# A hybrid decoder step: the last gathered-expert slots of tile 0 dealt out by other weights

## The diff under test

```diff
-W_IN, W_PQ, W_HEADS, W_PROMPT, W_INDEX, W_MID = 1, 2, 4, 5, 4, {"m": 4, "d": 2}
+W_IN, W_PQ, W_HEADS, W_PROMPT, W_INDEX, W_MID = 1, {1: 0, 2: 2}, 4, 5, 4, {"m": 4, "d": 2}
...
-FRONT = 5 * W_IN + 4 * W_HEADS + 8 * W_PQ + 16 * CHOOSE
-
-SHARES = [18 * CHOOSE, FRONT + 12 + 9 * W_PROMPT, FRONT - 8 * CHOOSE + 3 * W_INDEX + 2 * STEPS * sum(W_MID.values())]
+FRONT = 5 * W_IN + 4 * W_HEADS + 16 * CHOOSE
+
+SHARES = [18 * CHOOSE, FRONT + 8 * W_PQ[1] + 12 + 9 * W_PROMPT, FRONT + 8 * W_PQ[2] - 8 * CHOOSE + 3 * W_INDEX + 2 * STEPS * sum(W_MID.values())]
...
-                        share(W_PQ)
+                        share(W_PQ.get(t, 0))
```

## What the kernel has to compute

```
def chunk(xc):
    q = (xc @ w_pq).reshape(c, PEER_HEADS, 2, PEER_HALF)
    s = jnp.einsum('chpd,hpkd->chpk', q, sub_keys).astype(jnp.float32)
    sv, si = lax.top_k(s, PEER_TOPK)
    cand = (sv[:, :, 0, :, None] + sv[:, :, 1, None, :]).reshape(c, PEER_HEADS, -1)
    ...
    cv, ci = lax.top_k(cand, PEER_TOPK)
    eid = jnp.take_along_axis(cid, ci, axis=-1)
    gate = jax.nn.softmax(cv, axis=-1)
    act = jax.nn.gelu(jnp.einsum('chkd,cd->chk', u_emb[eid], xc), approximate=False)
    return jnp.einsum('chk,chkd->cd', (gate * act.astype(jnp.float32)).astype(xc.dtype), v_emb[eid])
```

## Where the time went without the edit

| | before |
|---|---|
| median of 3 runs | 998.35 us |
| profiled execution | 999.13 us, its span 997.3 us |
| TensorE busy | 727.0 us (73%) |
| VectorE busy | 690.2 us (69%) |
| ScalarE busy | 403.4 us (40%) |
| GpSimd busy | 611.1 us (61%) |
| moved by DMA | 377.54 MB, mean 379 GB/s |

### One profiled run, no edit

The page is one execution under the profiler, slowest core; times in us unless marked ns, Lnnn a source line. Parts: engine busy times, 40 slices in busy tenths (PEclk is TensorE's granted clock), DMA queues, the critical chain, the costliest instruction groups (busy, mean ns, idle before and its releaser), DMA issues.

```text
span 997.3 us, 13902 instructions
## 1 busy us (share of the span) xinstructions
PE 727.0 (73%) x4241; PEld 367.1 (37%) x4241; DVE 690.2 (69%) x1730; ACT 403.4 (40%) x1155; POOL 611.1 (61%) x593
## 2 busy tenths in 40 slices
PE   7999987765887878877559776876685576665444
PEld 3577545321444536644113322323132244221101
DVE  3633947988597653699978598999964355676542
ACT  1362233232666671333325434653456344142322
POOL 0100577767677776476776776767766465677670
PEclk9999999778999998998779997788677699886555
DMA  9953699999999999999999999999999999999996
GB/s 359 291 184 127 215 390 411 412 412 409 411 409 391 397 411 406 413 409 375 361 385 377 408 408 407 406 406 402 409 404 407 412 412 418 410 410 409 406 409 247
DMA packets 122779, 377.54 MB, mean 379 GB/s; under 512 B 16266, under 2 KB 40930, under 8 KB 118610
## 3 DMA queue, kind: packets, MB, share of 16 engines
q0 software_dynamic: 83568, 303.44, 77.2%
q1 hardware_dynamic: 38802, 73.00, 20.0%
q10 hardware_dynamic: 336, 0.22, 0.1%
HBM read 374.43 MB, written 2.50 MB: 378 GB/s over the span
## 4 chain that ended last, share of the span: by engine, by line
DVE 27%; DMA 23%; PE 22%; POOL 15%; issue 7%; SPq 3%; ACT 2%; POOLq 0%; ACTq 0%; DVEq 0%
PE bank L478 15%; DMA rows<-in_peer_v,eid 10%; POOL rows L2168 7%; DMA rows<-in_peer_u,eid 6%; PE acc L478 6%; DVE rows L1584 5%; POOL rows L2186 5%; DVE ql_t L1915 3%; DVE small L1914 2%; DMA first_u<-in_peer_u,eid 2%; SPq L2258 2%; DMA z<-in_cache_kv 2%; DMA x<-in_peer_u,eid 2%; PE bank L481 2%; DVE third_u L1584 1%
## 5 line engine op out<-in xcount | busy, mean ns | idle before, releaser
L478 PE MATMUL acc<-rows,spread 128*64 128x512 f32 (+1 forms) x1124 | 331.8, 710 | 141.9 <-DMA rows<-in_peer_v,eid 105.8
L2168 POOL DMA_INDIRECT rows<-in_peer_v,eid x254 | 267.0, 1051 | 125.3 <-issue 69.5
L2186 POOL DMA_INDIRECT rows<-in_peer_u,eid x162 | 174.3, 1076 | 68.7 <-issue 44.2
L478 PEld LDWEIGHTS acc<-rows,spread 128*64 128x64 f32 (+1 forms) x1124 | 84.3, 156 | 312.0 <-issue 233.3
L1584 DVE CUSTOM_DVE_ANT_0 rows<-rows,xr_even 128x1024 f32<-128x1024 f32 x89 | 108.3, 1218 | 47.5 <-DMA rows<-in_peer_u,eid 46.6
L1584 DVE CUSTOM_DVE_ANT_0 rows<-rows,xr_odd 128x1024 f32<-128x1024 f32 x73 | 89.3, 1223 | 27.2 <-DMA rows<-in_peer_u,eid 26.6
L1193 ACT ACTIVATE spread<-wide_consts,wts 128x64 f32<-128x64 f32 (+1 forms) x288 | 83.7, 337 | 4.7
L478 PE MATMUL acc<-more_v,spread 128*64 128x512 f32 (+1 forms) x140 | 68.5, 681 | 18.8 <-DMA rows<-in_peer_v,eid 12.3
L1184 ACT ACTIVATE gelus<-dots 128x2 f32<-128x2 f32 x144 | 28.6, 199 | 119.8 <-DVE dots L1584 119.3
L2186 POOL DMA_INDIRECT first_u<-in_peer_u,eid x33 | 34.2, 1036 | 62.8 <-DVE eid L2001 49.8
L1186 ACT ACTIVATE wts<-gelus,gate 128x1 f32<-128x1 f32 x288 | 69.1, 287 | 4.7
(11 more groups left out here) (295 smaller groups left out, 1273.0 us busy)
## 6 DMA issues: line engine op xcount, KB each, us to landing
wring<-in_w_pq SPq DMA_DIRECT2D x10, 1024.0 KB, 8.7
wring<-in_cache_ckv SPq DMA_DIRECT2D x40, 128.0 KB
rows<-in_w_in SPq DMA_DIRECT2D x2, 2048.0 KB, 14.7
wring<-in_w_pq SPq DMA_DIRECT2D x2, 2048.0 KB, 12.3
wring<-in_w_out SPq DMA_DIRECT2D x4, 1024.0 KB, 10.1
z<-in_w_pq SPq DMA_DIRECT2D x4, 1024.0 KB, 8.1
wring<-in_cache_kv SPq DMA_DIRECT2D x32, 128.0 KB, 16.0
rows<-in_peer_v,eid POOLq DMA_INDIRECT x254, 15.1
```

The source lines that it names most:

```text
L478: return T.matmul(o, lhsT=l, rhs=r, start=start, stop=stop, skip_group_check=True)
L2168: nc.gpsimd.indirect_dma_start(out=v_ring[V_PLACE[n]], out_offset=None, in_=inp["peer_v"], in_offset=bass.IndirectOffsetOnAxis(ap=eid[t][: ...
L2186: nc.gpsimd.indirect_dma_start(out=u_ring[U_PLACE[n]], out_offset=None, in_=inp["peer_u"], in_offset=bass.IndirectOffsetOnAxis(ap=eid[t][: ...
```

## Forecast, written ahead of the run

The prediction took transfers to bound tile 1's attention and VectorE the choice: 19 us added less 9 us saved, 10 us longer at most, about 8 us after some is given back; likeliest 1006 us, range 993 to 1010.

## Measured

The kernel now needs 0.75% more time.

The new dealing out takes 1007.04 us (median of 6 runs, 1004.89 to 1010.28), the old one beside it 998.85 us (997.92 to 1000.11). The ratio is 1.0075, 95% interval 1.0058 to 1.0093: slower by some 8 us. The prediction was 1006 us.

The account below looks back on a forecast made before the run.

Parts of the forecast that it names:

- The sum: Whole kernel: 19 us added in tile 1's attention less 9 us saved in the choice, some 10 us longer at most.
- give-back: Dips inside the attention and TensorE freed earlier for the query products return some of the 10 us, leaving about 8 us.
- The attention's term: Tile 1's attention: 7.5 added slots, each two gathers of 1.05 MB together, 2.6 us at 405 GB/s, 19 us in all.
- The transfers pace the attention: Tile 1's attention: transfers at 405 GB/s, next to no slack, set the pace; VectorE is busy 90 of 140 us.
- The choice is VectorE's: Choice: VectorE sets the pace, busy 90 of 100 us; transfers are down at 389 GB/s, gathers wait for dots.
- the 9 us forecast for it: Choice: 7.5 slots taken out give back 1.22 us of VectorE each, 9 us.
- The transfers left idle cannot be caught up behind: After the choice: its idle transfers cannot be made up, because 550 to 975 us already runs at 408 GB/s.
- The way to the other side: Attention held by its own dependent steps: added slots fill gaps, choice's 9 us come off, about 992 us; faster: chance 0.26.

## Afterwards

### Why the forecast of a slower kernel came true

**Main cause.** Tile 1's attention was already as full as its supply of gathered rows allows, so the slots moved into it lengthened it by 16.0 us (151.1 to 167.1 us), while the choice that they left became only 8.3 us shorter (112.0 to 103.7 us). The kernel went from 998.9 to 1007.0 us. That supply has two limits of nearly the same price, the transfers and GpSimd's issue of the gathers; with both lifted the moved slots cost 8 us in place of 16.

**The sum** was 19 us more in the attention less 9 us in the choice, 10 us at most and 8 us after some give-back. Measured were 16.0 less 8.3, that is 7.7 us, and 8.2 us in the medians. The attention's term was somewhat large: 7 slots came in by GpSimd's count (14 instructions more), and cost 2.3 us each where 2.6 us had been taken. The 2 us of give-back, by dips in the attention and an earlier TensorE, were a guess that no run shows; that the rest came to 8 us is luck in part.

**"The transfers pace the attention"**, from which the price of a moved slot was taken, was half of the cause. The profile before showed 405 GB/s there and 408 GB/s in the long stretch, and that was a true limit: with GpSimd relieved of one of its two gathers per slot the transfers ran at 410 GB/s and the moved slots still cost 17 us. But with each slot's bytes halved, and the transfers down at 222 to 235 GB/s, they cost 21 us. The second limit, which the prediction did not see, is GpSimd's issue of gathers: 1.03 us and 0.3 us up to the next, twice per slot, 2.66 us. The price of the bytes is 2.6 us, so the forecast number was right with either: that the limit left out costs the same as the one named is luck. With both relieved, the moved slots cost 8 us in the attention, the choice gave back 9.5 us, and the new dealing out was no slower (988.8 us against 991.0 us).

**What showed GpSimd in the profile before:** it was called busy 112 of 151 us in the attention, 74%, and so seemed to have room. But of its 38.7 us idle there 30.6 us were gaps of 0.3 us between two instructions (101 of them), and its waits for other engines came to some 8 us. Those gaps do not come free for more gathers, so it was nearly full. In the kernel after, its busy time there is 13.6 us longer and its gaps 2.4 us, which is all of the 16.0 us; its waits are again some 8 us.

**"The choice is VectorE's"** held for the kernel after and only in part for the kernel before. With half of each dot left out beside the choice, the choice of the new kernel fell by 12.9 us, that of the old by 5.3 us, where TensorE waited 22.9 us for gathered rows of v. Since the change takes slots out of that stage, and so both VectorE's work and bytes, the 9 us forecast for it were nearly met (8.3 us; VectorE's busy time fell by 8.1 us).

**"The transfers left idle cannot be caught up behind"** held: the choice fell from 389 to 363 GB/s, GpSimd's longest wait there for dots to free buffers rose from 2.2 us to 14.8 us, and the stretch behind ran at 398 GB/s in both kernels. The 5.3 us that the half dots took off the old choice were lost again there: that stretch became 5.1 us longer.

**The way to the other side** (the attention held by its own dependent steps, with gaps for more slots) did not come. It comes near only with both GpSimd and the transfers relieved, and even then the moved slots cost 8 us in the attention, and not nothing; by what was not tried.

### What to carry to other kernels

Work that is dealt out between two stages should go where its supply has room, and not where the engine that computes it is idle: VectorE was idle for a third of the attention, but neither the gathers' issue nor the transfers had much slack there. Before a limit is named, count each engine's issue gaps into its time, and take one suspected limit away at a time and then both: of two limits of equal price each looks innocent when it alone is removed. A gain in one stage is worth only what it moves forward for a saturated stretch behind it; ask how many bytes are left at its end.

### What had not been expected of the hardware

- A gather of 128 rows occupies GpSimd for as long with rows of 2 KB as with rows of 4 KB (means of 1.07 and 1.08 us for those of v in tile 1's attention, and 0.3 us up to the next); a plain load of the same 128 rows takes it 0.59 us.
- The busy share of the transfers reads 1.03 at 389 GB/s in the old choice as at 411 GB/s in the new attention with plain loads, and 0.99 at 363 GB/s in the starved choice of the new kernel. In this kernel it did not tell a full supply from a slightly starved one; the rate did, and so did the time from a gather's issue to its landing (10.0 us for a gather of v in the old choice, 7.0 us in the starved one).
- With fewer matmuls in the attention (503 for 595) TensorE's granted clock in the stretch fell from 0.94 to 0.85, which by an estimate took back about 11 us of busy time (114.67 us against 104 us at the old clock).
